# One reordering in the first stage of a streaming encoder layer: the recurrence's input products as a last pass of their own

**Profile.** How to read it: one execution, slowest core, us unless ns; L and a number is a source line. 1 busy time by engine, 2 the same in 40 slices (tenths; PEclk the granted TensorE clock), 3 DMA queues, 4 the chain that set the end, 5 groups by cost and what they waited for, 6 DMA issues and landing times. The chain is left out here.

```text
span 1620.3 us, 20614 instructions
## 1 busy us (share of the span) xinstructions
PE 1381.0 (85%) x7461; PEld 805.7 (50%) x7462; DVE 783.4 (48%) x1699; ACT 450.2 (28%) x973; POOL 183.5 (11%) x377
## 2 busy tenths in 40 slices
PE   3999995958889899999969998989962999999960
PEld 2565543646635466666536665644432444444430
DVE  0422216776547778889955564423345112121118
ACT  3221111111244466765135553001110111111110
POOL 0000004003010012211100000000000123223220
PEclk8999998978879999999989999999985899999985
DMA  8400017543031332422050002523238477775728
GB/s 321 162 4 4 30 49 198 179 139 51 6 77 37 105 129 68 135 68 76 6 190 2 1 1 111 188 67 111 91 120 290 163 251 245 272 263 203 259 102 306
DMA packets 139434, 205.85 MB, mean 127 GB/s; under 512 B 27589, under 2 KB 103557, under 8 KB 139141
## 3 DMA queue, kind: packets, MB, share of 16 engines
q1 hardware_dynamic: 123790, 161.13, 30.4%
q0 software_dynamic: 10656, 32.49, 5.6%
q10 hardware_dynamic: 4904, 11.10, 2.0%
HBM read 158.71 MB, written 43.98 MB: 125 GB/s over the span
## 5 line engine op out<-in xcount | busy, mean ns | idle before, releaser
L2209 PE MATMUL ps<-ex_wgu,ex_xT 128*128 x416 | 185.4, 599 | 4.1 <-ACT ex_xT L2248 2.5
L1366 DVE TENSOR_SCALAR_CACHE_REDUCE tk_eq<-sc,tk_cand 128x512 bf16<-128x512 f32 (+4 forms) x155 | 146.8, 1006 | 0.0
L1764 PE MATMUL ps<-hT,mergedT 128*128 128x512 f32 (+1 forms) x288 | 120.3, 601 | 4.8 <-DMA op_wr<-in_w_route_expert 4.8
L2209 PEld LDWEIGHTS ps<-ex_wgu,ex_xT 128*128 128x128 f32 x416 | 78.0, 193 | 93.3 <-issue 93.3
L1300 PE MATMUL ps<-zT,gt_w 128*128 128x352 f32 (+1 forms) x384 | 120.9, 468 | 0.0
L1300 PE MATMUL ps<-hT,gt_w 128*128 128x352 f32 (+1 forms) x336 | 105.8, 468 | 0.0
L2282 DVE SCALAR_TENSOR_TENSOR ex_hid<-ex_silu,ex_weight,ps 128x256 f32<-128x256 f32 x26 | 12.5, 480 | 185.6 <-ACT ex_silu L2254 185.6
L1300 PEld LDWEIGHTS ps<-zT,gt_w 128*128 128x128 f32 x384 | 73.1, 190 | 43.9
L2230 PE MATMUL ps<-ex_wd,ex_hidT 128*128 x208 | 93.6, 593 | 0.2 <-DVE ex_hidT L2289 0.2
L1329 ACT ACTIVATE mask<-sc,tk_cand 128x384 bf16<-128x384 f32 (+1 forms) x62 | 82.2, 1329 | 14.6 <-DVE tk_cand L1382 14.6
L1764 PEld LDWEIGHTS ps<-hT,mergedT 128*128 128x128 f32 (+1 forms) x288 | 51.0, 187 | 68.4 <-issue 62.9
(11 more groups left out here) (465 smaller groups left out, 2155.8 us busy)
## 6 DMA issues: line engine op xcount, KB each, us to landing
ex_wgu<-in_w_gate SPq DMA_DIRECT2D x16, 1024.0 KB, 7.4
ex_wgu<-in_w_up SPq DMA_DIRECT2D x16, 1024.0 KB, 9.9
ex_wd<-in_w_down SPq DMA_DIRECT2D x16, 1024.0 KB, 5.1
sp_ada_w<-in_w_ada SPq DMA_DIRECT2D x14, 1024.0 KB
cb_y<-y_dram ACTq DMA_DIRECT2D x16, 512.0 KB, 7.9
merge_left_dram<-qiT SPq DMA_DIRECT2D x8, 544.0 KB, 6.1
mg_gb<-gate_b_dram SPq DMA_DIRECT2D x8, 544.0 KB, 3.7
mergedT<-merge_left_dram SPq DMA_DIRECT2D x8, 544.0 KB, 4.7
```

The lines of the kernel that those rows point to most:

```text
L1366: return v.tensor_scalar(junk[j], m.sc[0:r, c:c + w], scalar, 0.0, op, ALU.add, accum_out=cnt[0:r, j:j + 1])
L1764: i = nc.tensor.matmul(m.ps[rows, 2 * (t % 2) + n, :], m.mergedT[:, k, t * P:t * P + r], m.wout[:, k, n * 512:(n + 1) * 512], start=k == 0 ...
L2209: j = nc.tensor.matmul(m.ps[:, 2 + b, :], xT[:, b, k, :], wgu[:, bass.ds(at, 1), k, :].rearrange("p o n -> p (o n)"), start=k == 0, stop=k ...
```

**Old kernel.**

| | us |
|---|---|
| median of 3 runs | 1634.99 (1629.71 to 1635.18) |
| the profiled execution, device time | 1622.0 |
| its span in the profile | 1620.3 |
| PE busy | 1381.0 (85% of the span) |
| DVE busy | 783.4 (48%) |
| ACT busy | 450.2 (28%) |
| mean granted clock of PE | 0.927 of full speed |

**Task.**

```
mod = silu(c) @ w_ada + b_ada                  # shift, scale, gate (twice)
h = rms_norm(x) * (1.0 + sc1) + sh1
proj = h @ w_in
u, q, k, v, qi, ki, wi, gate_a, gate_b = jnp.split(proj, IN_OFFSETS, axis=-1)
q = rms_norm(q.reshape(bsz, t_len, N_HEADS, HEAD_DIM), q_gain)
k = rms_norm(k, k_gain)
ki = rms_norm(ki, kidx_gain)
y_ssm, s_re, s_im = s5_scan(u, ...)            # the recurrence
attn = dsa_prompt(q, k, v, qi, ki, wi)         # attention over chosen keys
```

**Change tried.** The recurrence's products of all tiles become one pass at the end of the block's work on PE, the sample's first (`U_ORDER`), and the loop over the tiles keeps only queries, the rest and transposes. The transposes in that loop run two tiles behind the queries instead of one. The wait for `hT` of all tiles moves from the first `inputs` to `queries(2)`. Banks 4 and 5 now alternate by the place in `U_ORDER`, and ACT copies all the inputs out after all the squares. DVE evacuates tile t - 2 after the normalisation of tile t. SP waits for one copied input, the sample's, where it waited for nine. No instruction is added or removed.

```diff
+        U_ORDER = [PT, *range(T)]
...
-                sp.wait_ge(ue, TILES)
+                sp.wait_ge(ue, 1)
                 sp.dma_start(m.us_dram, m.us[:, :]).then_inc(qst, 16)
...
-                    if t < 2:
-                        pe.wait_ge(evd, t + 1)
-                        pe.wait_ge(eva, t + 1)
-                    else:
+                    if t <= 2:
+                        pe.wait_ge(evd, t + 1 if t < 2 else TILES)
+                        pe.wait_ge(eva, t + 1 if t < 2 else TILES)
+                    if t >= 2:
                         pe.wait_ge(sqr, t - 1)
...
                 def inputs(t):
                     r = rows_of(t)
-                    if t == 0:
+                    n = U_ORDER.index(t)
+                    if n == 0:
                         pe.wait_ge(wlu, 16)
-                        pe.wait_ge(evd, TILES)
-                        pe.wait_ge(eva, TILES)
-                    if t >= 2:
-                        pe.wait_ge(ue, t - 1)
+                    if n >= 2:
+                        pe.wait_ge(ue, n - 1)
...
-                inputs(0)
-                inputs(1)
-                transposes(0)
                 for t in range(2, TILES):
                     queries(t)
                     rest(t)
+                    transposes(t - 2)
+                transposes(PT - 1)
+                for t in U_ORDER:
                     inputs(t)
-                    transposes(t - 1)
-                transposes(PT)
+                    if t == 0:
+                        transposes(PT)
...
-                squares(1)
-                copy_u(0)
-                copy_u(1)
-                for t in range(2, TILES):
+                for t in range(1, TILES):
                     squares(t)
+                for t in U_ORDER:
                     copy_u(t)
...
                 normalise(1)
-                evacuate(0)
                 for t in range(2, TILES):
                     normalise(t)
-                    evacuate(t - 1)
+                    evacuate(t - 2)
+                evacuate(PT - 1)
                 evacuate(PT)
```

More of the change, by code:

```diff
@@ L247, in inputs @@
                     r = rows_of(t)
-                    if t == 0:
+                    n = U_ORDER.index(t)
+                    if n == 0:
                         pe.wait_ge(wlu, 16)
-                        pe.wait_ge(evd, TILES)
-                        pe.wait_ge(eva, TILES)
-                    if t >= 2:
-                        pe.wait_ge(ue, t - 1)
+                    if n >= 2:
+                        pe.wait_ge(ue, n - 1)
                     for k in range(KD):
                         lhs = m.hT[:, k, t:SEQ:T] if t < T else m.hT[:, k, SEQ:NT]
-                        i = nc.tensor.matmul(m.ps[0:r, 4 + t % 2, :], lhs, pw[:, k, 0:512], start=k == 0, stop=k == KD - 1)
+                        i = nc.tensor.matmul(m.ps[0:r, 4 + n % 2, :], lhs, pw[:, k, 0:512], start=k == 0, stop=k == KD - 1)
                     i.then_inc(up, 1)
@@ L334, in copy_u @@
                 def copy_u(t):
-                    act.wait_ge(up, t + 1)
-                    src = m.ps[0:rows_of(t), 4 + t % 2, :]
+                    n = U_ORDER.index(t)
+                    act.wait_ge(up, n + 1)
+                    src = m.ps[0:rows_of(t), 4 + n % 2, :]
                     if t < T:
```

**Outcome.** About level: a run takes 0.34% more time than it did.

| | median, us | runs |
|---|---|---|
| before | 1630.88 (1628.09 to 1635.18) | 20 |
| changed | 1636.43 (1631.41 to 1639.78) | 20 |

The ratio is 1.0034, with a 95% interval of 1.0025 to 1.0044: **slower by 5.5 us (4.1 to 7.2)**. The forecast was 4.2 us slower, with no change within 0.5% as the likeliest class and a range of 1630 to 1645. Its 1639.2 stood on the median of the three runs shown then, 1634.99; over twenty runs the median before is 1630.88. That start was 4.1 us too high and the cost 1.3 us too low, so the time came out 2.8 us off; that the two partly cancel is luck.

The account below looks back on a forecast made before the run. PE alone was taken to bound the loop. Wait 6.8, clock 2.3, transposes 1.8 and end 1.0 sum to 11.9 us against 7.75 before: 4.2 us more, 1639.2 from 1634.99, range 1630 to 1645.

Parts of the forecast that it names:

- The bare wait: At the loop's end, PE stands still 6.8 us before tile 7's transposes, waiting for DVE to evacuate tile 6.
- The end: After the last product, only its copy by ACT and the step to the next block remain: 1.0 us, stores hidden.
- rival (2): The wait at the loop's end does not come; only the end's gain is left, -5.0 us, 1630.0; chance 0.04.
- The clock: Behind the wait at the loop's end, PE runs at half speed for 4.6 us, costing 2.3 us.
- The loop: In the tile loop, the 6.63 us chain of squares, normalisation and evacuation is covered with 5.9 us to spare: cost 0.
- the beginning: Before the loop, the wait for all of `hT` only moves from `inputs(0)` to `queries(2)`: cost 0.
- the queues: SP waits about 13 us longer for evacuations 3 and 6, with stores queued behind; no cost was added.
- The next block: It begins 4.2 us later and passes the shift on in full; a warm clock at its start gives nothing back.
- (1): The clock does not fall in the wait at the loop's end; cost 1.9 us, 1636.9; chance 0.13.
- (3): The loop waits in every period, PE standing still seven times; 1649 if the chain takes 14 us; chance 0.03.
- (5): The change does nothing that shows: gap and gain cancel within 1 us; chance 0.05.
- (4): The clock stays low for 13.6 us behind the wait; cost 8.7 us, 1643.7, slower by 0.53%; chance 0.06.

Follow-up runs that it names:

- first experiment: Changed kernel with the transposes of tile 7 moved behind the sample's input products, filling PE's wait at the loop's end; ratio to before 0.9955.
- second experiment: Changed kernel with DVE evacuating tile 6 ahead of the sample tile's normalisation, which shortened the wait to 1.66 us; ratio to before 0.9984.
- fifth: Changed kernel with three extra, unused 128x512 DVE operations per normalisation from tile 2 on; ratio to before 1.0039.
- fourth experiment: Kernel before with only its last two input products moved, one between the last two sets of transposes, one after both; ratio to before 0.9973.
- eighth experiment: Changed kernel with 60 extra 128x128 transposes on PE in place of the wait ahead of tile 7's transposes; ratio to before 0.9998.
- seventh experiment: The first experiment with the sample's input product last instead of first, and SP's store of it last; ratio to before 0.9987.
- sixth experiment: The first experiment with queries of tile 2 no longer waiting for all nine tiles of hT; ratio to before 0.9939, median 1621.36 us.
- third experiment: Changed kernel with 8 extra products, result overwritten, on PE ahead of tile 7's transposes in place of the wait; ratio to before 1.0012, again 1.0013.
- second run: The same kernel as the first experiment, run again on another occasion; ratio to before 0.9975, block 159.52 us.

**Why the prediction was right, and where it was off.**

**The bound and the place.** PE alone bounds the loop: shown, since a wait of PE that was filled or shortened took its own length off the block (first and second experiment), and a chain 1.8 us longer in each tile cost nothing in the loop (fifth).

**The bare wait, 6.8 us.** Measured 6.62 at L268, with each link of the chain as read from the trace of before. Right.

**The end.** 1.0 us left after the last product; measured 0.85 from the copy's start, since the step to the next block's issue took 0.26 us behind a copy where 0.41 were read behind a store. Both ways of having it (first and fourth experiment) give a block of 161.02 us with the early fall, 159.52 without, against 164.03. The 5.0 us of rival (2) measured 4.5.

**The clock, 2.3 us: the term that was mis-sized.** I counted 4.6 us at half speed from PE's return, taken over from the end of the block before. It was 6.3: the transposes of tile 7 took 1.87 us where they take 0.87, 1.0 us, and the products stayed at half for 4.4 us more, 2.2 us, together 3.2. The sum becomes 6.8 + 3.2 + 1.8 + 0.9 - 7.75 = 5.0, against 5.4 in the profiles and 5.5 in the medians; 0.4 us have no name. SP's first issue of the next block came at 257.63, not at 253.2: PE's later start makes 1.5 us of that, the early fall 1.6 and the cost above the forecast 1.2.

The rule of the Trainium skill that I set beside it (TensorE: Matmul & The Clock Gate, Part 4: PE-mode transpose) gave 4.8, nearer than my 4.2. Counted as that rule counts, from the first product behind the transposes, the clock rose after 4.4 us here, close to the 4.6 of before. But in the fifth experiment it rose 2.4 us after the first product, and by that rule the eighth experiment should have lost the clock, while it stayed at 1.00. So only this one run speaks for the reason that the page gives, and two speak against it. Counting from PE's return, as I did, fails as well: 6.3 us here, 4.3 with the longer wait of the fifth experiment. What the two have in common is the whole stretch at half clock, 10.2 us from the fall to the rise; at the end of the block before it was 6.8 (247.2 to 254.0). Why the one is longer than the other stays open. The fall came 2.6 and 2.5 us into the wait, much sooner than the 4.7 us of the earlier trace rows; my argument that a wait of 6.8 us outlasts either delay was right with room to spare.

**The loop, cost 0; the beginning, cost 0; the queues, cost 0.** Right; 91 us of loop with PE busy in all of them. SP's longer waits showed nowhere.

**The next block.** "Counted from SP's start" holds within 2.2 us: that block took 113.6 to 115.8 us in the twelve profiles. "A warm clock gives nothing back" is supported but not settled: with a mean clock of 0.83 in its first 10 us it took 113.8 (seventh experiment), with 1.00 it took 114.5 (sixth). Before had 0.75 and 115.8, the longest, and one profile can't say why.

**The rivals.** (1) did not happen in the change; the third experiment shows what it would have given. (2), (3) and (5) are out by the one wait of 6.62 us. (4): the half clock lasted 10.2 us in all, 4.0 of them inside the wait, so neither the 13.6 us nor their 6.8 came.

**What to carry to other kernels.**

When work that hides a chain of waits is moved out of a loop, look at the last iteration: the loop here still covered the chain six times, and the seventh stood bare with nine independent products queued behind it. One of them inside the wait and one behind the last transposes are enough (fourth experiment); filling the wait with one (first experiment) turned 0.34% lost into 0.25 to 0.45% gained. An in-order queue wants its independent work kept for its waits, not in one piece after them.

**What the runs showed of the hardware that was not expected.**

The block's beginning before, the work that the second point speaks of (columns as in the earlier trace rows); this is one of the two profiles without the fall:

```profile
79.75:85.05 5.30, 2.59 (x26) 2.27 (x24) 3.64 (x12) 4.23 (x13) 0.00 (x0) 1.00 0.00 0
```

- Transposes back to back held the clock as products did: 8.7 us without a product, 1.00 throughout (eighth experiment).
- The clock also fell with no long wait. At the block's beginning PE has 2.6 us of transposes in 5.3 us (79.75 to 85.05 before), with waits of 0.8 and 1.9 us; in nine of the eleven profiles with it the clock fell at its end, for 3.4 us in seven of them and 6.8 in two. With those waits gone the sixth experiment has no such fall. A single wait of 1.66 us between dense stretches (second experiment) caused none.
- The same kernel can have such a fall in one execution and not in another: the first experiment has it, its second run has not, and the block is 1.5 us shorter.
- A longer wait can cost less than its length: 1.8 us more of standing still cost 0.7, as the half clock lasted 10.2 us either way and more of it passed in the wait (fifth experiment).
